# A hybrid decoder layer on 8 cores: keys of the first two blocks together, and four reorderings around norm, softmax and stores

## The diff under test

Five things. (1) The first feature tile of x and of the key weights is loaded, rounded and split by itself; the tokens of block 1 are loaded part by part between those of block 0 and the key weights, and the key products of blocks 0 and 1 are made together part by part, block 1's in PSUM banks 6 and 7. The values of both blocks follow. The warming products are 14, then 3 after the first rounded x tile and 2 after the first rounded weight tile, instead of 30. (2) The loads of a later block stand ahead of the write of the bias table, and VectorE prepares that table one block later. (3) The low part of the own tokens is made in four parts behind the value copies of blocks 3 and 4. (4) The first norm's sums are made behind all eight output tiles, four tiles at a time and then two by two, and their TensorE products stand one step later; the window maxima of stage 1 stand behind the decoder's softmax; the first own key projection no longer waits for the last key copy. (5) y is stored with the two tiles of a store side by side in DRAM, and the host turns it back.

```diff
-        squares_all, pair_d, pair_sq = b.sb("squares_all", [P, KD, T]), b.sb("pair_d", [P, 2, T]), b.sb("pair_sq", [P, 2, T])
+        squares_all, quad_d = b.sb("squares_all", [P, KD, T]), b.sb("quad_d", [P, 4, T])
...
         dve_parts = [i for i in range(2 * PARTS) if i != POOL_PART]
-        values_in = {}
+        keys_in, values_in = {}, {}
         for n in range(NB):
-            first = 0 if n == NB - 1 else 2
             for t in range(2):
-                values_in[n, t] = 4 * n + first + t + 1
-        keys_in = {(n, t): 4 * n + (2 if n == NB - 1 else 0) + t + 1 for n in range(NB) for t in range(2)}
+                if n < 2:
+                    keys_in[n, t], values_in[n, t] = 2 * n + t + 1, 4 + 2 * n + t + 1
+                else:
+                    late_keys = 2 if n == NB - 1 else 0
+                    keys_in[n, t], values_in[n, t] = 4 * n + late_keys + t + 1, 4 * n + 2 - late_keys + t + 1
+
+        def block_done(n):
+
+            return values_in[n, 1] if n < NB - 1 else 4 * NB
+
+        def part_of(n, p):
+
+            return 1 + (2 * p + n + 1 if n < 2 else PARTS * n + p + 1)
+
+        def key_bank(n, t):
+
+            return 6 + t if n == 1 else t
 
         stages = [(c, hh) for c in range(OB) for hh in range(2)]
...
-                for p in range(PARTS):
+                sp.dma_start(xraw[:, 0, 0:1], io["xp"][0, :, 0:1]).then_inc(first_x_in, 16)
+                sp.dma_start(kv_raw[0][:, 0:1], io["wK"][:, 0:1]).then_inc(first_w_in, 16)
+                sp.dma_start(xraw[:, 0, 1:KP], io["xp"][0, :, 1:KP]).then_inc(x_in[0], 16)
+                sp.dma_start(kv_raw[0][:, 1:KP], io["wK"][:, 1:KP]).then_inc(weights_in[0], 16)
+                load_x(1, 0)
+                for p in range(1, PARTS):
                     load_x(0, p)
                     load_kvw(p)
+                    load_x(1, p)
                 for p in range(PARTS):
                     load_kvw(PARTS + p)
-                for p in range(PARTS):
-                    load_x(1, p)
                 sp.dma_start(graw[:], io["wG"]).then_inc(gw_in, 16)
                 late = ((ident, "c_ident"), (tri, "c_tri"), (causal, "c_causal"), (kct, "cache_kT"), (vc, "cache_v"))
                 for dst, src in ((relb, "rel_bias"), (onehot, "c_onehot"), (unseen, "c_unseen")):
...
                     sp.dma_start(dst[:], io[src]).then_inc(consts_in, 16)
                 sp.dma_start(xo_raw[:], io["xo"]).then_inc(xo_in, 16)
                 for n in range(2, NB):
+                    sp.wait_ge(kv_full, block_done(n - 2))
+                    for p in range(PARTS):
+                        load_x(n, p)
                     if n == 4:
-
                         sp.wait_ge(ext_ready, 2)
                         sp.dma_start(io["ext"], ext[:].unsqueeze(1).broadcast_to([8, P, HJ])).then_inc(tables_out, 16)
-                    sp.wait_ge(kv_full, 4 * (n - 1))
-                    for p in range(PARTS):
-                        load_x(n, p)
                 for i, n in enumerate(("g1", "b1", "g2", "b2")):
                     sp.dma_start(gb[:, i], io[n]).then_inc(gb_in, 16)
...
-                    store(io["y"][k:k + 2].rearrange("k p t -> p k t"), y[:, k:k + 2])
+                    store(io["y"][:, k:k + 2], y[:, k:k + 2])
                 sp.wait_ge(stored, 16 * len(stores))
...
-                keep_warm(30, bank[7])
+                keep_warm(14, bank[7])
+                pe.wait_ge(x_hi, 1)
+                keep_warm(3, bank[7])
+                pe.wait_ge(weights_hi, 1)
+                keep_warm(2, bank[7])
+                for k in range(KP):
+                    pe.wait_ge(x_split, k + 1)
+                    pe.wait_ge(kvw_dve, k + 1)
+                    for t in range(2):
+                        tok = slice(t * P, t * P + P)
+                        pe.matmul(bank[t][:], xh[:, 0, k, tok], kvh[0][:, k], start=(k == 0), stop=False)
+                        pe.matmul(bank[t][:], xh[:, 0, k, tok], kvl[0][:, k], start=False, stop=False)
+                        pe.matmul(bank[t][:], xl[:, 0, k, tok], kvh[0][:, k], start=False, stop=False)
                 for p in range(PARTS):
-                    for t in range(2):
-                        keys(0, t, (p,))
+                    for n in range(2):
+                        for t in range(2):
+                            if (n, p) != (0, 0):
+                                keys(n, t, (p,))
                 for p in range(PARTS):
                     for t in range(2):
                         values(0, t, (p,))
-                for n in range(1, NB - 1):
+                for t in range(2):
+                    values(1, t)
+                for n in range(2, NB - 1):
                     for t in range(2):
                         keys(n, t)
-                    if n == 1:
-
+                    if n == 2:
+                        pe.wait_ge(k_taken, 4)
                         pe.wait_ge(ext_in, 48)
                         pe.matmul(bank[7][0:8, 0:HJ], relb[:], onehot[:], start=True, stop=True).then_inc(ext_full, 1)
                     for t in range(2):
...
                 pe.wait_ge(gmax_ready, 1)
                 pe.transpose(bank[7][0:H, 128:256], gmax[:], ident[:]).then_inc(gmax_turned, 1)
 
+                pe.wait_ge(k_taken, NCH - 1)
+                projection(MK)
                 pe.wait_ge(k_taken, NCH)
-                projection(MK)
                 pe.wait_ge(mdiag_ready, 1)
                 pe.matmul(bank[7][:, 256:256 + H], ones[0:H], mdiag[:], start=True, stop=True).then_inc(mbc_full, 1)
...
                     product(step, xgh, xgl, gained_split if step == F1 else None)
-                    if step == F1 + 1:
+                    if step == F1 + 2:
                         pair_sums()
...
-                for p in range(PARTS):
+                act.wait_ge(first_x_in, 16)
+                copy(xh[:, 0, 0:1], xraw[:, 0, 0:1]).then_inc(x_hi, 1)
+                act.wait_ge(first_w_in, 16)
+                copy(kvh[0][:, 0:1], kv_raw[0][:, 0:1]).then_inc(weights_hi, 1)
+                act.wait_ge(x_in[0], 16)
+                copy(xh[:, 0, 1:KP], xraw[:, 0, 1:KP]).then_inc(x_hi, 1)
+                act.wait_ge(weights_in[0], 16)
+                copy(kvh[0][:, 1:KP], kv_raw[0][:, 1:KP]).then_inc(weights_hi, 1)
+                round_x(1, 0)
+                for p in range(1, PARTS):
                     round_x(0, p)
                     round_kvw(p)
+                    round_x(1, p)
                 for p in range(PARTS):
                     round_kvw(PARTS + p)
-                for n in range(NB - 1):
-                    take_keys(n, 0)
-                    if n:
-
-                        act.wait_ge(kv_full, 4 * n)
+                for n in range(2):
+                    for t in range(2):
+                        take_keys(n, t)
+                act.wait_ge(gw_in, 16)
+                act.wait_ge(zeroed, 2)
+                copy(gw[:, :, 0:8], graw[:]).then_inc(weights_hi, 1)
+                for n in range(1, NB - 1):
+                    if n > 1:
+                        take_keys(n, 0)
+                    act.wait_ge(kv_full, block_done(n - 1))
                     for p in range(PARTS):
                         round_x(n + 1, p)
-                    take_keys(n, 1)
-                    if n == 0:
-                        act.wait_ge(gw_in, 16)
-                        act.wait_ge(zeroed, 2)
-                        copy(gw[:, :, 0:8], graw[:]).then_inc(weights_hi, 1)
+                    if n > 1:
+                        take_keys(n, 1)
                     if n == 2:
                         act.wait_ge(xo_in, 16)
...
 
-                def add_pair(i):
-
-                    d = slice(2 * i, 2 * i + 2)
-                    dve.wait_ge(LN[0]["moved"], 2 * i + 2)
-                    ins = nc.vector.tensor_tensor(pair_d[:], x1[:, 0:2] if i == 1 else pair_d[:], x1[:, d], ALU.add)
-                    ins.then_inc(LN[0]["sums"], 1) if i == 3 else own(ins)
-
-                def add_squares(i):
-
-                    d = slice(2 * i, 2 * i + 2)
-                    dve.wait_ge(LN[0]["squared"], i + 1)
-                    ins = nc.vector.tensor_tensor(pair_sq[:], squares_all[:, 0:2] if i == 1 else pair_sq[:], squares_all[:, d], ALU.add)
-                    ins.then_inc(LN[0]["sums"], 1) if i == 3 else own(ins)
+                def add_tiles(n_sem, count, four, first, second):
+
+                    dve.wait_ge(n_sem, count)
+                    own(nc.vector.tensor_tensor(four[:, 0:4], first, second, ALU.add))
+                    nc.vector.tensor_tensor(four[:, 0:2], four[:, 0:2], four[:, 2:4], ALU.add).then_inc(LN[0]["sums"], 1)
 
...
+                    dve.wait_ge(weights_hi, i + 2)
+                    nc.vector.tensor_tensor(kvl[half][:, ks_], kv_raw[half][:, ks_], kvh[half][:, ks_].bitcast(F32), ALU.subtract).then_inc(kvw_dve, 1)
+
+                def split_first(i, k):
+
+                    dve.wait_ge(x_hi, i + 1)
```

(60 more changed lines are left out.)

## The program it belongs to

```python
def decoder_layer(x, ml_state, swa_fn, w_in, ..., w_out, ln1_g, ln1_b, w_ffn_in, w_ffn_out, ln2_g, ln2_b):
    mix, state = token_mixers(x, ml_state, swa_fn, w_in, b_ig, b_fg, ml_g, sinks, rel_bias)
    x = layer_norm(ALPHA * x + mix @ w_out, ln1_g, ln1_b)
    gate, up = jnp.split(x @ w_ffn_in, 2, axis=-1)
    x = layer_norm(ALPHA * x + (jax.nn.silu(gate) * up) @ w_ffn_out, ln2_g, ln2_b)
    return x, state

def layer_norm(x, g, b):
    xf = x.astype(jnp.float32)
    mu = jnp.mean(xf, -1, keepdims=True)
    var = jnp.mean(jnp.square(xf - mu), -1, keepdims=True)
    return ((xf - mu) * lax.rsqrt(var + LN_EPS) * g + b).astype(x.dtype)

def mlstm_chunkwise(q, k, v, i_pre, f_pre, C0, n0, m0):
...
        C_new = a[..., None, None] * C + jnp.einsum('bhsd,bhse->bhde', kw, vc)
```

## Where the time went without the edit

| | |
|---|---|
| time, median of 3 runs | 542.29 us (541.35 to 544.93) |
| the profiled execution | 542.34 us, span 540.6 us on core 0 |
| spans of the 8 cores | 534.0 to 540.6 us, granted clock 0.988 to 0.994 |
| TensorE (PE) busy | 515.1 us, 95% |
| VectorE (DVE) busy | 299.8 us, 55% |
| ScalarE (ACT) busy | 203.5 us, 38% |
| GpSimd (POOL) busy | 177.5 us, 33% |
| first 10 us | granted clock 1.00, 207 GB/s |
| 520 to 530 us | PE busy 6.49 us |
| after 530 us | PE busy 0.00 us, 97 GB/s; stores of y issued from 531.93 us |

### One profiled run, no edit

The page is one execution under the profiler, slowest core; times in us unless marked ns, Lnnn a source line. Parts: engine busy times, 40 slices in busy tenths (PEclk is TensorE's granted clock), DMA queues, the critical chain, the costliest instruction groups (busy, mean ns, idle before and its releaser), DMA issues.

```text
span 540.6 us, 9317 instructions; the slowest of 8 cores (534.0 to 540.6 us)
## 1 busy us (share of the span) xinstructions
PE 515.1 (95%) x3798; PEld 484.2 (90%) x3798; DVE 299.8 (55%) x579; ACT 203.5 (38%) x336; POOL 177.5 (33%) x203
## 2 busy tenths in 40 slices
PE   9899999899999999999999998999999999999990
PEld 8798898888998899978888888999999999999980
DVE  3622210241212572476758697689897997556644
ACT  3602120221102322065456455345565645544422
POOL 0200000000000744045653483264655654443323
PEclk9999999999999999999999998999999999999996
DMA  7870235602310042335231553467756556566613
GB/s 217 279 193 9 79 40 79 146 11 80 118 40 1 0 143 95 88 125 162 79 113 55 163 158 104 118 176 199 202 180 192 172 182 186 157 175 181 184 55 79
DMA packets 26338, 67.79 MB, mean 125 GB/s; under 512 B 4156, under 2 KB 9240, under 8 KB 26168
## 3 DMA queue, kind: packets, MB, share of 16 engines
q1 hardware_dynamic: 26296, 67.20, 43.6%
HBM read 63.88 MB, written 3.44 MB: 125 GB/s over the span
## 4 chain that ended last, share of the span: by engine, by line
PE 81%; DVE 9%; DMA 3%; ACT 3%; issue 1%; SPq 1%; POOL 0%; ACTq 0%; DVEq 0%
PE psum L663 15%; PE psum L664 15%; PE psum L665 15%; PE psum L644 5%; PE psum L646 5%; PE psum L645 5%; PE psum L628 4%; PE psum L630 4%; PE psum L629 4%; PE psum L700 2%; DMA wkraw<-in_wK 2%; DVE dsq L1397 1%; DVE pw L1362 1%; DMA raw<-in_wO 1%; PE psum L796 1%
## 5 line engine op out<-in xcount | busy, mean ns | idle before, releaser
L514 POOL TENSOR_TENSOR wlo<-raw,whi 128x256 fp32r<-128x256 f32 x149 | 144.2, 985 | 319.9 <-ACT whi L990 319.8
L990 ACT ACTIVATE whi<-raw 128x1024 fp32r<-128x1024 f32 (+1 forms) x90 | 93.3, 1041 | 109.7 <-DMA raw<-in_wF 45.2
L663 PE MATMUL psum<-xgh,whi 128*128 128x262 f32 x352 | 101.1, 287 | 2.0 <-DVE xgl L1487 2.0
L664 PE MATMUL psum<-xgl,whi 128*128 128x262 f32 x352 | 100.6, 286 | 0.0
L665 PE MATMUL psum<-xgh,wlo 128*128 128x262 f32 x352 | 100.4, 285 | 0.0
L1512 DVE TENSOR_TENSOR wlo<-raw,whi 128x768 fp32r<-128x768 f32 (+1 forms) x73 | 76.2, 1046 | 40.4 <-ACT whi L990 40.1
L663 PEld LDWEIGHTS psum<-xgh,whi 128*128 128x128 f32 x352 | 67.2, 191 | 2.5 <-DVE xgl L1487 2.2
L664 PEld LDWEIGHTS psum<-xgl,whi 128*128 128x128 f32 x352 | 67.3, 191 | 0.0
L665 PEld LDWEIGHTS psum<-xgh,wlo 128*128 128x128 f32 x352 | 67.1, 191 | 0.0
L646 PE MATMUL psum<-wvh,xl 128*128 128x256 f32 x224 | 63.4, 283 | 0.0
L644 PE MATMUL psum<-wvh,xh 128*128 128x256 f32 x224 | 63.3, 283 | 0.0
(11 more groups left out here) (326 smaller groups left out, 1066.7 us busy)
## 6 DMA issues: line engine op xcount, KB each, us to landing
raw<-in_wF SPq DMA_DIRECT2D x44, 512.0 KB, 4.5
raw<-in_w SPq DMA_DIRECT2D x16, 512.0 KB, 3.6
xraw<-in_xp SPq DMA_DIRECT2D x28, 256.0 KB, 4.9
raw<-in_wA SPq DMA_DIRECT2D x14, 512.0 KB, 3.9
raw<-in_wO SPq DMA_DIRECT2D x8, 512.0 KB, 3.6
raw<-in_w SPq DMA_DIRECT2D x8, 384.0 KB, 3.2
wvraw<-in_wV SPq DMA_DIRECT2D x4, 520.0 KB, 13.5
wkraw<-in_wK SPq DMA_DIRECT2D x4, 512.0 KB, 9.0
```

Of the source, the lines that this page charges most:

```text
L514: ins = nc.gpsimd.tensor_tensor(wlo[:, s % RAW_SLOTS, part], raw[:, s % RAW_SLOTS, part], whi[:, s % HI_SLOTS, part].bitcast(F32), ALU.sub ...
L663: pe.matmul(out, a_hi, xhi[:, k], start=first, stop=False)
L664: pe.matmul(out, a_hi, xlo[:, k], start=False, stop=False)
L990: copy = lambda dst, src, scale=1.0: nc.scalar.activation(dst, src, ACT.Copy, scale=scale)
```

## Forecast, written ahead of the run

The prediction took TensorE to bound the kernel, busy 515.1 of 540.6 us; gains of 4 + 1.0 + 0.6 + 1.1 + 1.4 + 0.7 = 8.8 us gave 533.5 us, between 530.5 and 537.0.

## Timing with the edit

Change in run time: -1.3%.

| | before | after |
|---|---|---|
| time, median | 542.71 us (541.35 to 544.93, 4 runs) | 535.88 us (534.99 to 536.23, 4 runs) |
| ratio after to before | | 0.9871, 95% interval 0.9852 to 0.9891 |
| profiled execution | 542.34 us, span 540.6 us, core 0 | 536.23 us, span 534.4 us, core 7 |
| spans of the cores | 534.0 to 540.6 us, mean 539.0 | 529.4 to 534.4 us, mean 531.4 |
| TensorE busy | 515.1 us | 512.3 us |

A forecast was written before the change was run, and what follows sets the result against it.

The forecast's parts named there:

- the opening: At the kernel's start: first key product near 7 us instead of 9.70, fewer gaps behind it; 4 us won.
- the wait for a later block's tokens: At block 4: the 1.5 us wait for xl behind the bias table's write goes, but block 5 slows; 1.0 us won.
- the first norm: Sums moved behind the last tiles free TensorE's 2.0 us wait for xgl but delay later work; 1.4 us net.
- the stores: At the tail: rows of 2,080 bytes instead of 1,040 in the four stores; perhaps 0.7 us won.
- the key copy: At the key copy: TensorE's wait for ks goes; 0.6 us won.
- the softmax: At the decoder's softmax: the wait for sw goes, since the window maxima now stand behind that chain; 1.1 us won.
- one gap of about 0.5 us: In the opening, behind the first key product: the only gap left, where the kernel before had 2.1 us of gaps.
- the collision at block 5: The table's write, now behind block 4's tokens, slows block 5; 1.0 us still counted won from block 4's 1.5 us wait.
- The slower way that was named: Opening: fewer warming products let the clock fall, adding 6 us; block 5's tokens 3 us late; 545 us; slower by over 1%: 0.02.

## Afterwards

### Why the prediction was right about the sign and the range, and wrong in four of its six terms

The forecast was 533.5 us, 8.8 us less than before, in a range of 530.5 to 537.0; measured was 535.88 us, 6.8 us less. It counted only idle stretches of TensorE and its late start. These are where the change acts, but the sum left out that the granted clock can fall behind a stall. Of its six terms two were too large (the opening, the wait for a later block's tokens), two too small by the traces (the first norm, the stores), and the key copy and the softmax about right; the errors partly cancel, so that the sum came as close as 2.4 us is in part luck.

**The main cause.** TensorE stands idle less and runs less at its lower clock, and no single part makes the whole gain. The largest part, by these figures, is the first norm, whose sums no longer stand between the output tiles: TensorE's stall of 2.0 us before the SwiGLU is gone on every core. With the sums put back into the changed kernel the gain over the kernel before was 4.1 us (ratio 0.9925, 0.9893 to 0.9956) where the changed kernel's ratio, 0.9871, gives 7.0: a difference of 2.9 us, uncertain by about 2 (an estimate from the two intervals). Moved alone, on the kernel before, they gave 1.8 us (ratio 0.9967, 0.9951 to 0.9983). The opening together with the table's new place gave 1.5 us (0.997, 0.9952 to 0.9989). The layout of y gave 1.1 us, unclear (0.998, 0.9954 to 1.0007), but 2.3 us in the mean of the cores' traces. The softmax order and the key copy were not run by themselves; their waits shrank by 0.8 and 0.6 us in the traces. Nor was the low part of the own tokens in four parts, for which TensorE has no wait in the rows of either kernel. By these figures the parts sum to 5.8 us, and to 6.9 us with the norm's 2.9 us inside the changed kernel; with intervals of 0.9 to 2 us to either side of the measured ones, that this meets the measured 6.8 proves little.

**The first norm, predicted 1.4 us: the stall was right, two sizes were not.** The prediction took 2.0 us of TensorE's idle time before the SwiGLU and gave 0.6 back for sums made later. Nothing was given back: the four sums end 5.4 us after they start and TensorE's products with them follow one step later without a wait. And there was more to win than the stall. On four of the eight cores of the kernel before, the granted clock fell behind the 2.0 to 2.3 us of idleness. Windows of core 4 of that kernel (granted clock in the third column from the end; the wait ends at 325.5 us):

```profile
318.00:326.00 8.00, 6.01 (x50) 5.80 (x50) 7.28 (x11) 4.30 (x8) 6.40 (x7) 1.00 0.40 131
326.00:328.00 2.00, 2.00 (x14) 2.00 (x13) 1.97 (x3) 1.37 (x2) 2.00 (x3) 0.62 0.43 109
328.00:330.00 2.00, 2.00 (x11) 2.00 (x11) 2.00 (x3) 0.00 (x0) 1.00 (x1) 0.53 0.41 162
330.00:332.00 2.00, 2.00 (x14) 1.79 (x12) 0.42 (x1) 0.49 (x2) 0.00 (x0) 1.00 0.00 0
```

From 326 to 330 us this core's products ran in good part at the lower of the two levels, 1.2 instead of 2.4 GHz, so 14 and 11 of them fall in a window of 2 us; in the changed kernel, here core 7, 19 and 17 do:

```profile
326.00:328.00 2.00, 2.00 (x19) 2.00 (x18) 1.97 (x3) 0.98 (x2) 2.00 (x2) 1.00 0.59 180
328.00:330.00 2.00, 2.00 (x17) 1.88 (x17) 2.00 (x2) 0.00 (x0) 1.67 (x2) 1.00 0.39 113
```

The stretch from the SwiGLU's first product to its second half took 136.5 to 136.9 us on the four cores without the dip, 138.3 to 139.4 us on the four with it, and 134.9 to 135.5 us after the change. So the stall cost 2 us everywhere, and the clock another 1.7 us on half of the cores (0.38 and 0.47 of two windows of 2 us). With the sums moved alone, on the kernel before, this stretch shrank by 2.5 us in the mean of the cores, and the time fell by 1.8 us, with an interval from 0.9 to 2.7. The Trainium skill (TensorE: Matmul & The Clock Gate, What's actually happening) says that the granted clock has only a half and a full level; by that, values like 0.62 are windows that hold some of each, and the rows around them, 1.00 and near 0.50, agree.

**The opening, predicted 4 us: it gave about 1.5, and only beside the table's new place.** The step that failed was "one gap of about 0.5 us". The first product did start earlier, by 2.6 us in the mean (7.7 against 10.3 us). But with block 1's tokens between the weight parts, the whole second part of the key weights is rounded at 14.09 us on the slowest core of the changed kernel, where the kernel before had it at 9.89 us on its slowest; in the mean of the cores it is 12.5 against 10.5 us. First the kernel before, then the changed kernel:

```profile
7.15 1.06 ACT L990 ACTIVATE wkh<-wkraw 128x1024 fp32r<-128x1024 f32 x1 [2.93 <-DMA wkraw<-in_wK]
...
9.89 1.06 ACT L990 ACTIVATE wkh<-wkraw 128x1024 fp32r<-128x1024 f32 x1 [1.08 <-DMA wkraw<-in_wK]
```

```profile
5.69 0.63 ACT L1025 ACTIVATE wkh<-wkraw 128x512 fp32r<-128x512 f32 x1 [1.17 <-DMA wkraw<-in_wK]
8.64 0.63 ACT L1025 ACTIVATE wkh<-wkraw 128x512 fp32r<-128x512 f32 x1 [2.02 <-DMA wkraw<-in_wK]
14.09 1.06 ACT L1025 ACTIVATE wkh<-wkraw 128x1024 fp32r<-128x1024 f32 x1 [1.15 <-DMA wkraw<-in_wK]
18.37 1.06 ACT L1025 ACTIVATE wkh<-wkraw 128x1024 fp32r<-128x1024 f32 x1 [1.48 <-DMA wkraw<-in_wK]
```

All of them end a wait for the DMA. The gaps of TensorE between its first key product and its first value product rose from 1.1 to 2.3 us in the mean (12.3 us for 48 products, 24.8 us for 96, at 0.234 us each). Block 3's keys start at 81.1 us with the old opening (24 cores in three profiles) and at 79.6 us with the new one (40 cores in five): 1.5 us.

**The wait for a later block's tokens, predicted 1.0 us won: nothing was won against the kernel before, but 3.5 us would have been lost without it.** The step that failed was the 1.0 us counted as won, for which no row stood. The write of the bias table, 1.5 MB, runs for 32.5 us at 49 GB/s, and from its issue to the rounding of the tokens loaded behind it on the same queue 35 us pass: in the kernel before it is issued at 68.64 us and the next tokens are rounded at 103.70 us; in the changed kernel at 89.75 and 124.78 us. Both times that is 1.5 us too late for TensorE, at block 4 and at block 5 (core 0). On the slowest core of the changed kernel it was 2.5 us, and there the granted clock fell behind it:

```profile
128.00:130.00 2.00, 1.87 (x5) 1.51 (x6) 1.27 (x3) 1.21 (x3) 0.00 (x0) 0.50 0.83 241
```

The prediction had seen the collision at block 5 but not that the write moves one block later together with the block that it delays. With the opening alone on the kernel before, the table waits for a product that now stands in block 2, so its write is issued 1.6 us later (70.22 us, core 0), although TensorE is ready for block 4 no later than before (103.4 against 103.7 us): block 4 waited 3.4 us, and in the 4 us behind the granted clock was 0.62 and 0.53. That kernel was 1.9 us slower than before (ratio 1.0035, 1.002 to 1.005), and with the table's new place added it was 1.5 us faster. With the write behind block 5's tokens instead of block 4's, and all else as in the changed kernel, the wait is gone on every core and the kernel was 2.6 us faster than the changed kernel (ratio to the kernel before 0.9823, 0.9799 to 0.9847). The Trainium skill (DMA: Bandwidth & Descriptors, Queues, rings and completion order) says that each DMA engine takes the descriptors of a ring in the order of the ring. By that rule tokens behind a long write on the same queue start only behind it on each engine that carries the write, and the trace agrees: the distance is 35 us in three kernels, and a part of the tokens moved meanwhile.

**The softmax and the key copy, predicted 1.1 and 0.6 us.** The key copy's 0.6 us went on every core. The wait for sw (the decoder's softmax), 1.4 us in the mean of the cores, went too, but a wait for ptw (the window attention's turned weights), 0.6 us in the mean and 1.1 us on the slowest core, took its place. In the three kernels with the new order all 24 cores wait for ptw, 0.4 to 2.9 us, and none for sw; in the five with the old order 3 of 40 wait for ptw, 0.4 to 0.6 us, and all wait for sw. That it comes from the window maxima, which now stand later on VectorE, is argued from the order of the code; no run had the softmax order alone.

**The stores, predicted 0.7 us: 2.3 us in the mean of the cores.** The 0.7 stood without a row behind it; the layout does more than that. The rates of DMA at the end of core 0, in 40 slices of 0.23 us, kernel before and changed kernel:

```profile
GB/s 0 0 0 69 342 347 310 342 361 356 241 106 300 296 185 176 180 139 162 194 166 148 106 116 42 37 9 5 0 0 0 0 0 0 0 0 0 0 0 0
DMA packets 1088, 1.07 MB, mean 118 GB/s; under 512 B 64, under 2 KB 1088, under 8 KB 1088
```

```profile
GB/s 0 0 0 0 0 203 416 361 250 342 416 351 28 250 398 416 361 398 416 130 0 0 0 0 0 0 0 0 0 0 0 0 0 0 0 0 0 0 0 0
DMA packets 576, 1.07 MB, mean 118 GB/s; under 512 B 64, under 2 KB 64, under 8 KB 576
```

With rows of 1,040 bytes the rate on this core halves, from about 340 to about 170 GB/s, in the second part of the stores; with rows of 2,080 bytes it does not. The row length alone does not slow a store, for core 6 of the kernel before keeps over 300 GB/s with rows of 1,040 bytes (slices of 0.15 us):

```profile
GB/s 0 0 0 0 0 0 0 0 0 125 333 381 333 305 312 347 347 381 354 284 49 187 354 291 367 381 312 361 361 347 340 243 7 0 0 0 0 0 0 0
```

Cores 6 and 7 of the kernel before, those with the first and the last store by their own span, ended 10.8 and 10.9 us after their last product; the other six needed 12.1 to 14.1 us. From first to last packet the four stores took 3.5 to 5.7 us over the cores before, and 3.3 to 3.4 us after. Why the rate halves on some cores is open: that they then store at the same time as others would fit, but the spans of the cores have no common zero, and no run had fewer cores storing. The time of the kernel shows the 2.3 us only in part: with the layout alone it fell by 1.1 us, between 2.5 faster and 0.4 slower.

**The slower way that was named** was a falling clock in the opening, for want of warming products. It did not come in the profiled execution of the changed kernel, where the granted clock is 1.00 from 0 to 30 us on all eight cores, but the other kernels with this opening show that it can. With the norm's sums put back, TensorE idled 3.1 us on core 1 before its last warming products, and the clock fell 0.6 us after the first key product:

```profile
9.65 0.71 PE L821 MATMUL psum<-ones 128*128 128x128 f32 x4 [3.07 <-ACT wkh L1025]
10.47 0.47 PE L873 MATMUL psum<-wkh,xh 128*128 128x512 f32 x1
```

On six more of the 32 cores of these four kernels it fell in the opening, behind waits of 1.8 to 2.6 us for a later part of the key weights.

### What to carry to other kernels

Read the queue as a resource of its own: a small-looking transfer, here 1.5 MB that take 32.5 us, delays whatever is issued behind it, and a part of a change that shifts the blocks in time can turn a wait of 1.5 us into one of 3.4. Price an idle stretch of TensorE with the clock behind it: look at the granted clock in the windows after each stall, on every core, before you sum up. Parts of a change that share a queue are to be tried together as well as alone, since the opening alone was 1.9 us slower than the kernel before, and together with the table's new place 1.5 us faster.

### What the runs showed of the hardware that was not expected

- In the traces of the eight kernels, 64 cores, TensorE idled 51 times for 1.45 to 1.75 us between products, and the granted clock stayed at 1.00 each time. In or soon behind 1.95 to 2.1 us of idleness it fell to 0.5 in 17 of 41 cases, and with 3 us and more in 8 of 9. The slowest core of the changed kernel idled 2.5 us and then had 0.50 from 128 to 130 us.
- Four stores of 266 KB each in rows of 1,040 bytes fell to about 150 to 200 GB/s on five of the eight cores and took up to 5.7 us; in rows of 2,080 bytes they took 3.3 to 3.4 us on all eight.
- The write of 1.5 MB from 8 partitions, in rows of 1,536 bytes, ran for 32.5 us at 49 GB/s, and tokens behind it on the same queue were rounded 35 us after its issue.
